# A mixer cycle re-ordered: where three evictions, GpSimd's small sums and its weight loads stand

**Profile.** The page is one execution under the profiler, slowest core; times in us unless marked ns, Lnnn a source line. Parts: engine busy times, 40 slices in busy tenths (PEclk is TensorE's granted clock), DMA queues, the critical chain, the costliest instruction groups (busy, mean ns, idle before and its releaser), DMA issues.

```text
span 748.8 us, 12339 instructions; the slowest of 8 cores (739.7 to 748.8 us)
## 1 busy us (share of the span) xinstructions
PE 629.1 (84%) x4160; PEld 352.8 (47%) x4160; DVE 285.3 (38%) x484; ACT 255.0 (34%) x416; POOL 97.3 (13%) x186
## 2 busy tenths in 40 slices
PE   0247699779587576899999769999999999999995
PEld 0123456446364343445555345555555555444474
DVE  1362726339267262544344553121122122113243
ACT  1246744665566324122222656211111211112111
POOL 2002203504525142000000000000000000000000
PEclk9758899999899877889999979999999999999997
DMA  8994945613509843287353032566665322000212
GB/s 195 223 197 117 163 75 93 109 34 57 128 13 159 184 137 135 42 219 191 55 101 57 2 57 56 96 105 110 107 108 104 58 39 39 1 0 15 99 71 99
DMA packets 18076, 72.03 MB, mean 96 GB/s; under 512 B 2400, under 2 KB 7648, under 8 KB 13024
## 3 DMA queue, kind: packets, MB, share of 16 engines
q0 software_dynamic: 7440, 44.70, 34.9%
q1 hardware_dynamic: 10576, 26.55, 10.9%
HBM read 108.07 MB, written 7.86 MB: 155 GB/s over the span
## 4 chain that ended last, share of the span: by engine, by line
PE 73%; DMA 9%; issue 6%; ACT 5%; DVE 5%; POOL 2%; SPq 0%; DVEq 0%; ACTq 0%; POOLq 0%
PE ps L457 43%; PE ps L663 13%; PE ps L639 5%; DMA xT<-x 5%; PE ps L648 4%; DMA pstr<-poolM 3%; PE ps L614 2%; DMA first<-w_ada 1%; PE ps L492 1%; ACT hT L719 1%; PE ps L471 1%; PE ps L506 1%; DVE ntmp L914 1%; POOL Xb L1130 1%; PE ps L516 1%
## 5 line engine op out<-in xcount | busy, mean ns | idle before, releaser
L457 PE MATMUL ps<-hT,ring 128*128 128x512 bf16 (+1 forms) x1824 | 350.8, 353 | 20.0 <-DVE modT L868 8.2
L457 PEld LDWEIGHTS ps<-hT,ring 128*128 128x128 bf16 x1824 | 180.8, 100 | 177.3 <-issue 38.5
L1050 DVE TENSOR_TENSOR actT<-ps,silt 128x512 bf16<-128x512 f32 (+1 forms) x66 | 39.6, 602 | 146.8 <-PE ps L457 138.6
L842 ACT ACTIVATE silt<-ps 128x512 f32<-128x512 f32 (+1 forms) x66 | 34.6, 526 | 143.3 <-PE ps L457 142.8
L663 PE MATMUL ps<-actT,fow 128*128 128x512 bf16 (+1 forms) x396 | 72.6, 345 | 0.0
L1043 DVE SCALAR_TENSOR_TENSOR xT<-ps,modT,xT 128x512 f32<-128x512 f32 (+1 forms) x48 | 31.3, 660 | 96.2 <-PE ps L663 74.4
L696 ACT ACTIVATE sqb<-xT 128x512 bf16<-128x512 f32 (+1 forms) x48 | 25.9, 555 | 109.0 <-DVE xT L1043 78.3
L663 PEld LDWEIGHTS ps<-actT,fow 128*128 128x128 bf16 x396 | 38.9, 98 | 33.1
L1121 POOL TENSOR_SCALAR sbf<-Xb,eout,ein 128x128 bf16<-128x128 f32 x64 | 29.7, 476 | 103.4 <-DVE Xb L993 71.7
L648 PE MATMUL ps<-mergedT,ring 128*128 128x512 bf16 (+1 forms) x192 | 38.6, 363 | 0.1
L483 PE MATMUL ps<-sqx,onesb 128*128 128x512 bf16 (+1 forms) x24 | 8.3, 507 | 34.1 <-DVE sqx L885 32.7
(11 more groups left out here) (125 smaller groups left out, 664.7 us busy)
## 6 DMA issues: line engine op xcount, KB each, us to landing
first<-w_ada POOLq DMA_DIRECT2D x12, 1024.0 KB, 10.9
ring<-wffin POOLq DMA_DIRECT2D x11, 1024.0 KB, 10.5
xT<-x SPq DMA_DIRECT2D x8, 1024.0 KB, 14.3
ring<-w_mrg POOLq DMA_DIRECT2D x8, 768.0 KB, 11.2
fow<-wffout POOLq DMA_DIRECT2D x6, 704.0 KB, 13.7
y<-xT SPq DMA_DIRECT2D x8, 512.0 KB, 3.2
ring<-w_head POOLq DMA_DIRECT2D x4, 768.0 KB, 14.8
invb<-invc SPq DMA_DIRECT2D x4, 640.0 KB, 5.4
```

The lines of the kernel that those rows point to most:

```text
L457: ins = pe.matmul(pt[:, 0:n], w[:, kc, :], hT[:, kc, t0:t0 + n], start=kc == 0, stop=kc == KC - 1)
L842: act.activation(silt[:, N[it] % 2, 0:n], ps_of(it, 0)[:, 0:n], AF.Silu, bias=0.0, scale=1.0).then_inc(a_ff, 1)
L1050: dve.tensor_tensor(actT[:, j, t0:t0 + n], ps_of(it, 1)[:, 0:n], silt[:, N[it] % 2, 0:n], ALU.mult).then_inc(v_act, 1)
```

**Starting point.**

| what | value |
|---|---|
| time, median of 3 runs | 750.63 us (748.26 to 750.73) |
| profiled execution: its own time | 750.34 us |
| its span, slowest core (all: 739.7 to 748.8) | 748.8 us |
| TensorE busy | 629.1 us (84%) |
| VectorE, ScalarE, GpSimd busy | 285.3, 255.0, 97.3 us |
| TensorE busy, 100 to 125 us | 22.20 of 25 us |
| 125 to 150 us, 150 to 175 us | 20.57, 19.73 |
| 175 to 200 us, 200 to 225 us | 17.10, 21.09 |
| 225 to 250 us, 250 to 275 us | 21.34, 13.83 |
| 500 to 749 us | 240.92 of 249 us |
| TensorE in 100 to 250 us, idle for VectorE's `modT` at `pf` | 8.2 us, 2 times |
| the same, idle for a load of `w_ada` | 3.1 us, 2 times |

**Task.**

```python
h = rmsnorm(x, norm1_g) * (1.0 + scale1) + shift1          # scale, shift, gate: SiLU(c) @ w_ada + b_ada
zq, zf_fwd, zf_bwd, zi, zog, zpool, zga, zgb = split(h @ w_in)
f = lb + (1 - lb) * sigmoid(zf)                             # per direction; k = 1 - f, v = zi
S_t = diag(f_t) S_{t-1} + k_t v_t^T ;  o_t = S_t^T q_t      # 4 heads of 128, forward and backward scan
o_a = rmsnorm_per_head(o_f + o_b) * norm_g * silu(zog)
o_b = pool_w per group (mean_pool(zpool) - zpool) * pool_scale
merged = sigmoid(zga) * (o_a @ w_branch_a) + sigmoid(zgb) * (o_b @ w_branch_b)
x = x + gate1 * (merged @ w_out)
x = x + gate2 * ((silu(g) * u) @ w_ffn_out)                 # g, u = split(h2 @ w_ffn_in); then a final rmsnorm
```

**Change tried.**

`pf(nx+1, 0)`, the first piece of the next-but-one head's gates, is computed behind `po` instead of ahead of it, and its two sigmoid evictions become an item `se` of their own behind the norms `nm`. In cycle 0 the output gates `zog` 2 and 3 go from ahead of `gs(1,1)` to behind `ge(1,1)` and `ada` 6. The ten `zp` blocks are spread 0, 5 and 5 over the cycles instead of 3, 3 and 4. GpSimd's sums `lin` and `h1c` go from the item `ge` to `gs`; `mcol` stays. Loads that follow `ada`, `pq` or `zp` inside the cycles are issued at the next `ge` or `end` item of GpSimd's list instead of at once.

```diff
--- before.py
+++ after.py
@@ -123,11 +123,11 @@
         order += [("sc", hh, 0, 1), ("sc", hh, 1, 1), ("pq", nx, 0), ("sc", hh, 2, 1)]
         order += [("u", hh, 0, 0), ("u", hh, 0, 1), ("st", hh, 0), ("pq", nx, 1), ("gs", nx, 0), v[nx][0], ("ada", 5 + 2 * hh)]
         order += [("u", hh, 1, 0), ("u", hh, 1, 1), ("st", hh, 1)] + on[1] + [("pq", nx, 2), v[nx][1]]
-        order += [("zog", 2), ("zog", 3)] if hh == 0 else []
         order += [("gs", nx, 1), ("ge", nx, 0), v[nx][2], ("u", hh, 2, 0), ("u", hh, 2, 1), ("st", hh, 2)] + on[2]
-        order += zp[3 * hh:3 * hh + 2] + [("ge", nx, 1), ("ada", 6 + 2 * hh), zp[3 * hh + 2]]
+        order += [[], zp[0:2], zp[5:7]][hh] + [("ge", nx, 1), ("ada", 6 + 2 * hh)]
+        order += [[("zog", 2), ("zog", 3)], zp[2:4], zp[7:9]][hh] + [("end", hh)] + [("po", hh, tg) for tg in range(3)]
         order += [("pf", nx + 1, 0)] if hh < 2 else [zp[9]]
-        order += [("end", hh)] + [("po", hh, tg) for tg in range(3)] + [("nm", hh, tg) for tg in range(3)]
+        order += ([zp[4]] if hh == 1 else []) + [("nm", hh, tg) for tg in range(3)] + ([("se", nx + 1)] if hh < 2 else [])
     order += [("mg", 0, 0), ("tr", 3, 0, 0), ("tr", 3, 0, 1), ("mg", 0, 1)] + [("sc", 3, tg, 0) for tg in range(3)]
     order += [("tr", 3, 1, 0), ("tr", 3, 1, 1), ("mg", 0, 2), ("on", 2, 0), ("sc", 3, 0, 1), ("sc", 3, 1, 1)] + p1[0]
     order += [("sc", 3, 2, 1), ("u", 3, 0, 0), ("u", 3, 0, 1), ("st", 3, 0), ("on", 2, 1), ("ada", 11)] + p2[0] + p1[1]
@@ -424,7 +424,12 @@
                 through[k] = full(it, PSUM_OF[it[0]] - 1)
         BEGINS = {it: k for k, it in begins.items()}
         NEXT_IN = {wprev[k]: k for k in range(len(wblocks)) if wprev[k] is not None}
-        LOAD_AFTER = {it: NEXT_IN[k] for k, it in ends.items() if k in NEXT_IN}
+        LOAD_AFTER = {}
+        for k, it in ends.items():
+            if k in NEXT_IN:
+                if it[0] in ("ada", "pq", "zp") and ORDER.index(("tr", 0, 0, 0)) < ORDER.index(it) < ORDER.index(("mg", 0, 0)):
+                    it = next(q for q in ORDER[ORDER.index(it):] if q[0] in ("ge", "end"))
+                LOAD_AFTER.setdefault(it, []).append(NEXT_IN[k])
 
         def wtile(k, o, shp):
             n_el = int(np.prod(shp))
@@ -734,15 +739,16 @@
                         act.wait_ge(t_full, full(it, tg))
                         act.activation(oaT[:, hh, t0:t0 + n], ps_of(it, tg)[:, 0:n], AF.Silu, bias=0.0,
                                        scale=1.0).then_inc(a_zog, 1)
-                elif kind == "pf":
-                    _, hh, tg = it
+                elif (kind == "pf" and (it[1] < 2 or it[2] > 0)) or kind == "se":
+                    hh = it[1]
+                    tg = it[2] if kind == "pf" else 0
                     t0, n, g = TGS[tg]
                     for dr in range(2):
                         if hh >= 1:
                             act.wait_ge(a_lf, 2 * (hh - 1) + dr + 1)
                             act.wait_ge(v_kd, 2 * (hh - 1) + dr + 1)
-                        act.wait_ge(t_full, full(it, dr))
-                        act.activation(SGt[:, dr, t0:t0 + n], ps_of(it, dr)[:, 0:n], AF.Sigmoid, bias=0.0,
+                        act.wait_ge(t_full, full(("pf", hh, tg), dr))
+                        act.activation(SGt[:, dr, t0:t0 + n], ps_of(("pf", hh, tg), dr)[:, 0:n], AF.Sigmoid, bias=0.0,
                                        scale=1.0).then_inc(a_sg, 1)
                 elif kind == "gl":
                     hh = it[1]
@@ -1080,7 +1086,7 @@
                     load_block(wb_of[("ada", 4)])
                     load_block(wb_of["zp"])
                     pool.memset(sct[:].rearrange("p a b -> p (a b)"), 0.0).then_inc(p_z, 1)
-                if kind == "ge":
+                if kind == "gs":
                     _, hh, dr = it
                     if hh >= 1:
                         pool.wait_ge(a_cs, 4 * (hh - 1) + 2 * dr + 2)
@@ -1095,6 +1101,8 @@
                         pool.wait_ge(p_h1, hh + 1)
                         pool.tensor_tensor(lin[:, 1, :], h1c[:], BBt[:, 1, :].rearrange("p (c t) -> p c t", t=CH)[:, :, CH - 1],
                                            ALU.add).then_inc(p_lm, 1)
+                elif kind == "ge":
+                    _, hh, dr = it
                     if dr == 1:
                         pool.wait_ge(a_cs, 4 * hh + 4)
                         if hh >= 2:
@@ -1133,7 +1141,8 @@
                     pool.wait_ge(v_qq, 8)
                     load_block(wb_of[("m", 2)])
                 if it in LOAD_AFTER:
-                    load_block(LOAD_AFTER[it])
+                    for k in LOAD_AFTER[it]:
+                        load_block(k)
                 if kind == "ff" and it[2] == 2 and it[1] % 2 == 0 and 2 <= it[1] <= 12:
                     pool.wait_ge(v_mg, 24)
                     load_block(wb_of[("fo", it[1] // 2 - 1)])
```

**Predicted.** TensorE, walking its list in order, was taken to bound the kernel in the mixer cycles. Cycles 0, 1 and 2 were to add 15 + 9 + 9 = 33 us, less some for closing gaps: about 781 us, range 766 to 792.

**Effect.** The edit cost 5.6% of the run time.

The changed kernel takes 793.16 us (median) against 750.63 before: slower, ratio 1.0564 with a 95% interval of 1.0548 to 1.0579. The forecast was 781 us in a range of 766 to 792, so the direction held and the size fell just outside the range. The profiled execution has spans of 779.5 to 790.2 us by core; core 6 is the slowest, and on the same core the span before was 747.7 us. What follows is read on core 6 unless another is named.

A forecast was written before the change was run, and what follows sets the result against it.

The forecast's parts named there:

- The main cause: Cycles 0 to 2: deferred w_ada loads hold TensorE, in cycle 1 until 192.3 us, 9.7 us late; they outweigh the gains.
- GpSimd's moved sums as the brake: Cycle 1: the load stands behind the sum awaiting VectorE's second scan (182.67 us), issued about 183.2 instead of 173.78.
- a wait of about 2 us for a PSUM bank: Cycle 1: through the sigmoid table, a bank for the next pf comes about 2 us later.
- Cycle 0 as the worst: Cycle 0: w_ada wait until about 142 us, zog to 153, head 2's block near 161; next pf 15 us later.
- with slack behind it, about 9 us too: Cycle 2: same load delay as cycle 1, a merge block queued ahead, slack behind; about 9 us longer.
- a merge block ahead of it in the queue: Cycle 2: a merge block queued ahead of the late load, with no time of its own given.
- less some for gaps that close: Whole kernel: closing gaps reduce the 33 us sum by an unstated amount, giving about 781 us.
- the sum of 33: Whole kernel: added time of cycles 0, 1 and 2, 15 + 9 + 9 = 33 us.
- one price, 9.1 us: All cycles: a w_ada block lands 9.1 us after its issue.
- The freed time: Cycle 1's 4.49 us modT wait and two table loads in each of cycles 0 and 1; about 740 us if blocks land early.

**Why the prediction was right in its cause and short in its size.**

A cycle runs from the first transpose of a head to that of the next (the last one to the first pooling product). Its lengths are medians of the eight cores. Waits and times of single loads are those of core 6, the slowest core of the profiled execution after the change, where no other is named.

**The main cause was named, and holds.** The forecast said that loads of the adaLN weight blocks (`w_ada`), issued later by GpSimd, would hold TensorE, which walks one list in order. The changed kernel took 793.16 us against 750.63; with the deferred loads alone issued again right behind their slot's last use, everything else as changed, it took 754.07 us. So 39.1 of the 42.5 us hang on the place of the loads. TensorE's waits for the adaLN blocks rose from 2.7 to 47.6 us, and fell to 5.7 us with the loads put back.

**GpSimd's moved sums as the brake: right, with some luck in the number.** The forecast placed cycle 1's load behind the sum that waits for VectorE's second scan, about 9.4 us later than before. Measured from the cycle's first transpose, it went out 10.6 us later and came into use 9.0 us after that, and cycle 1 grew by 8.7 us where 9 were forecast. The sum came out so near partly by luck: the load left 1.2 us later than forecast, while a wait of about 2 us for a PSUM bank, forecast for this cycle, fell into the next one. With the sums alone put back the kernel took 776.88 us: 16.3 us hang on their standing ahead of the late loads. The Trainium skill, page "DMA: Bandwidth & Descriptors", section "Rules for kernel authors", has the rule that the change goes against: issue a transfer early, compute, and wait for it late. The trace agrees: in cycle 1 the time from issue to use was 9.0 us before and after, and the later issue turned up as TensorE's wait, 11.33 us where it had been 1.12.

**Cycle 0 as the worst: right, a little small.** Forecast 15 us more, measured 16.9. The forecast had TensorE wait for the adaLN block that shares the queue with head 3's, then run the output gates `zog`, then wait for head 2's block, which can load only behind `zog`; the trace shows those waits at 18.08 and 7.22 us. From the end of `zog` to the use of head 2's block the forecast had 8 us, and it took 9.3. `zog` itself ran slower behind the long wait, 10.41 us at a granted clock of 0.84 against 8.81 at 1.00 on the slowest core before, but the forecast's 11 us from the end of the long wait to the end of `zog` had room for that (11.3). With the output gates alone at their old place the kernel took 782.16 us.

**The step that failed: cycle 2, "with slack behind it, about 9 us too".** The forecast gave this cycle the same late load as cycle 1, a merge block ahead of it in the queue, and slack behind it; it measured 13.8 us more. The slack was there. Before the change TensorE idled 6.46 us ahead of the pooling products for their matrices, and after it this wait is gone:

```profile
222.76 0.59 POOL L1067 DMA_DIRECT2D first<-w_ada  x1 [1.73 <-PE ps L568]
...
232.90 0.99 PE L471 MATMUL ps<-scT,first 128*128 128x2 bf16 x32 [1.56 <-DMA first<-w_ada]
...
262.15 1.76 PE L614 MATMUL ps<-pstr,zpool 128*128 128x256 bf16 x14 [6.46 <-DMA pstr<-poolM]
```

But the wait ahead of that was mis-sized, twice. First, the delay was not the same: measured from the cycle's first transpose, the load went out 14.8 us later than before, not 10.6 as in cycle 1. The scan that the moved sum waits for ended 4.0 us later in this cycle than in cycle 1. Of that, 1.5 us stood in the profile of before too, and 1.93 us is the PSUM bank that the late sigmoids hold, which the forecast had booked in cycle 1. Second, the block was issued as the second of three and came into use 14.7 us after its issue, where it had taken 10.1 (median of the cores: 13.5 against 9.4). TensorE stood 18.18 us where it had stood 1.56, and one `zp` block more came on top. With the adaLN block alone put first in the queue its issue to use was 8.7 us in cycle 2, and the kernel took 786.43 us, 6.7 us less. Cycle 2 was then 2.8 us shorter, so the queue accounts for more than half of the 4.8 us that the forecast lacked there; that the rest is the later issue and the added block is read from the rows and was not tried by itself. The forecast named the block queued ahead and gave it no price.

**The deduction "less some for gaps that close" did not come.** It took 2.6 us off the sum of 33; the three cycles together grew by 39.4 us (sum of their medians). The slowest core adds a little, as the blocks do not land alike on all cores: in cycle 2 the adaLN block took 14.5 to 15.2 us from issue to use on cores 0, 3, 4 and 6, whose spans were 788 to 790 us, and 11.4 to 12.5 us on the other four, with spans of 780 to 782 us. The forecast had one price, 9.1 us, for all. Why the cores differ was not tried.

**The freed time was real and small.** The forecast counted the `modT` waits and the two table loads in each of cycles 0 and 1 as gains, and put the kernel at about 740 us were the blocks to land in time. With loads and output gates put back and the rest kept, the kernel took 748.54 us, 0.4% less than before. The `modT` waits fell from 8.1 to 3.2 us, but TensorE then waited 10.0 us at `po` for GpSimd's scaled states, 8.9 of them in cycle 0, which had lost the three `zp` blocks that stood there. Shortening the wait of one engine brought it sooner to the next.

**What to carry to other kernels.**

When a load moves in an engine's list, look at what that engine waits for between the old place and the new one: the load inherits the wait, and in-order consumers inherit the landing behind it. Price every load by issue to use with all that shares its queue at that moment (here, on one core, 8.7 to 9.0 us alone or first in the queue, 12.4 behind one block and 14.7 as the second of three), and check for each block what its slot's last reader is, since moving that reader moves the load as well. Work that seems movable may be the cover of a wait; ask what the engine will stand at once it is gone.

**What the runs showed of the hardware beyond expectation.**

In the changed kernel GpSimd's ten-column sums took 0.20 us by themselves (core 6, at 202.66), but 2.70 us beside VectorE's scan (130.17 to 132.87, the scan ending at 132.88) and 1.25 us beside VectorE's `kT` product (to 207.18, the product ending at 207.11): each came to its end with the VectorE instruction it ran beside. The Trainium skill, page "SBUF — State Buffer", section "SBUF: two separate sides", says that a VectorE instruction with two SBUF inputs and a GpSimd instruction that reads SBUF share a port pair as an exclusive lock. The trace agrees, and here the lock stood ahead of the load: the last sum took 1.24 to 1.25 us in all three cycles, about 1 us of delay in each.

TensorE's granted clock fell with its long idle stretch. The windows view of the changed kernel, core 6 (window, us; busy us and instructions by engine; granted clock, DMA share, GB/s):

```profile
130.00:147.00 17.00, 0.00 (x0) 0.00 (x0) 9.69 (x10) 4.38 (x6) 9.09 (x9) 0.53 0.56 109
147.00:160.00 13.00, 12.73 (x110) 7.60 (x111) 0.17 (x1) 4.81 (x8) 0.87 (x2) 0.83 0.01 1
```

In 17 us without a matmul the mean grant is 0.53, near the lower of its two levels (1.2 of 2.4 GHz), and the 13 us of work behind them still have 0.83.
